# A decoder layer on eight cores: input order at the start, first attention scores inside the last mixer iteration, and the last scaling on VectorE

## What was changed

Three parts. **Start:** SP issues gn, then x1 as soon as x0 has landed, then the other constants; x2 as soon as x1 has landed, memT after x2, x3 after memT. POOL issues wk and idb after x0, wu, wv, wg after x1, wout after x2, and pooled_rows(0) comes behind that wait. n(1) moves ahead of iteration -1, and mem_norm into iteration 0 behind the folds. There are four `stg` tiles. **Attention:** the squares, sums and root of n2,0 and half of hmid(0) move into iteration 6; behind the loop s2(0, h) stand between o, ep and wo of block 7; make_B is cut in two with the sample norm between; hmid(1) and the normalisations are spread between the additions. **Tail:** VectorE scales all eight channels, one at a time between the last additions; POOL and ScalarE have no part in it.

```diff
@@ SP @@
             load_x(0)
-            for dst, src in ((gn, gains), (mask, c_mask), (invc, c_invcnt), (glag, gla_g), (psc, pscale), (wpf, w_poolT)):
+            e.dma_start(out=gn[:], in_=gains).then_inc(*S.dma("gn", 0))
             q.wait_ge(*S.at("x0", 0))
             load_x(1)
+            for dst, src in ((mask, c_mask), (invc, c_invcnt), (glag, gla_g), (psc, pscale), (wpf, w_poolT)):
+                e.dma_start(out=dst[:], in_=src).then_inc(*S.dma("consts", src.tensor.name))
             q.wait_ge(*S.at("x1", 0))
+            load_x(2)
+            q.wait_ge(*S.at("x2", 0))
             e.dma_start(out=memT[:], in_=memp).then_inc(*S.dma("memT", 0))
             q.wait_ge(*S.at("memT", 0))
-            load_x(2)
-            q.wait_ge(*S.at("x2", 0))
             load_x(3)
@@ POOL @@
             g_.wait_ge(*S.at("x0", 0))
             load(wk[:], wi_k, "w_k")
+            load(idb[:], c_ident, "w_id")
+            g_.wait_ge(*S.at("x1", 0))
             load(wu_[:], wi_u, "w_u")
             load(wv[:], wi_v, "w_v")
-            load(idb[:], c_ident, "w_id")
             load(wg[:], wi_g, "w_g")
...
+            g_.wait_ge(*S.at("x2", 0))
+            load(wout[:], w_out, "w_out")
             pooled_rows(0, range(4))
             keep_u(0)
-            g_.wait_ge(*S.at("w_g", 0))
-            load(wout[:], w_out, "w_out")
             load(wkm, w_km, "w_mk")
@@ TensorE @@
             z(0)
+            n(1)
...
                     for gi in range(4):
                         fold(gi, 0)
                         fold(gi, 1)
+                    mem_norm()
                 kt(nx)
+                if b == NBLK - 2:
+                    take(("n2", 0))
+                    sums(("n2", 0), sq2x, NB, range(4))
...
+            s2(0, 0)
             o(b, 0)
+            s2(0, 1)
             o(b, 1)
+            s2(0, 2)
+            s_ep()
             ep(b, 0)
             ep(b, 1)
-            take(("n2", 0))
-            sums(("n2", 0), sq2, NB, range(4))
-            s_ep()
+            ssum(0, 0)
+            s2(0, 3)
+            ssum(0, 1)
+            take(("n2", 1))
+            sums(("n2", 1), sq2, NB, range(4))
             for j in range(4):
                 wo(b, j)
             s_wo()
+            ssum(0, 2)
+            ssum(0, 3)
+            make_B(range(2))
+            s_norm_q()
+            make_B(range(2, 4))
+            s_q()
...
-            down(NP - 1, 4, range(0, 6))
+            down(NP - 1, 4, range(0, 3))
             ny(3)
-            down(NP - 1, 4, range(6, 8))
+            down(NP - 1, 4, range(3, 8))
             ny(4)
@@ ScalarE @@
+                if b == NBLK - 2:
+                    a.wait_ge(*S.at("ps_full", ("g", b, 1)))
+                    a.wait_ge(*S.at("ps_out_dve", ("wo", 1, 3)))
+                    sqr2(("n2", 0), 0, (0, 1), sq2x)
...
+                if b == NBLK - 2:
+                    a.wait_ge(*S.at("ps_out_dve", ("k", nx)))
+                    sqr2(("n2", 0), 0, (2, 3), sq2x)
                 v(nx, 0)
...
+            sqr2(("n2", 1), NB, (0, 1))
             state_bf(b, 0)
+            a.wait_ge(*S.at("pool_p", 0))
+            a.wait_ge(*S.at("pooled", (b, 3)))
+            exps(0, 0)
             osquare(b, 0)
+            exps(0, 1)
             osquare(b, 1)
+            exps(0, 2)
             ep(b, 0)
             ep(b, 1)
...
+            inverse(0, 0)
+            exps(0, 3)
+            inverse(0, 1)
+            sqr2(("n2", 1), NB, (2, 3))
+            root2(1)
+            inverse(0, 2)
+            a.wait_ge(*S.at("ps_out_dve", ("wo", 5, 3)))
+            sqr2(("n2", 2), 2 * NB, (0, 1))
...
+            inverse(0, 3)
             for kt in range(8):
                 ps = take(("B", kt, 1))
@@ VectorE @@
                 if b >= 0:
                     for j in range(3):
                         add_x(b, j)
+                if b == NBLK - 2:
+                    hmid(0, range(4))
                 if b + 2 < NBLK:
                     scan(b + 2)
                 if b >= 0:
                     add_x(b, 3)
...
             masked(b, 0)
             masked(b, 1)
+            hmid(0, range(4, 8))
             state(b, 0)
...
-            add_down(NP - 1, 4, range(0, 6))
-            y(3)
-            add_down(NP - 1, 4, range(6, 8))
+            add_down(NP - 1, 4, range(0, 4))
+            for c in range(4):
+                y(3, range(c, c + 1))
+                add_down(NP - 1, 4, range(c + 4, c + 5))
+            y(3, range(4, 8))
             y(4)
```

More of the change, by code:

```diff
@@ L196, in write_program @@
         memT = at("memT", [128, 8, 256], F32, 117504)
+        stg = row([(f"stg{i}", [128, 2, 256], F32) for i in range(4)], 125696)
         xbf = xT.bitcast(BF16)
@@ L342, in sync_program @@
                 q.wait_ge(*S.at(f"S_out{i % 2}", i))
[L343 to L344 removed]
+            for i in range(4):
+                q.wait_ge(*S.at(f"stg_out{i}", "mv"))
             for name in ("pool_s", "pool_p", "gla_p"):
@@ L574, in s_wo, with sums @@
                 i.then_inc(*S.inc("ps_full", "swo"))
+            def sums(key, sqb, n_, of):
+                ps = tile(key)
+                for qq in of:
+                    p.wait_ge(*S.at("sq2", (key, qq)))
+                    for c in range(2):
+                        i = e.matmul(ps[:, 0:n_], lhsT=ones_bf[:], rhs=sqb[qq % len(sqb)][:, c, 0:n_], start=qq == 0 and c == 0, stop=qq == 3 and c == 1)
+                    i.then_inc(*(S.inc("ps_full", key) if qq == 3 else S.inc("sq2_used", (key, qq))))
             p.wait_ge(*S.at("ones", 0))
@@ L646, in pe_program @@
                     s_norm()
-            def sums(key, sqb, n_, of):
-                ps = tile(key)
-                for qq in of:
-                    p.wait_ge(*S.at("sq2", (key, qq)))
-                    for c in range(2):
-                        i = e.matmul(ps[:, 0:n_], lhsT=ones_bf[:], rhs=sqb[qq % 2][:, c, 0:n_], start=qq == 0 and c == 0, stop=qq == 3 and c == 1)
-                    i.then_inc(*(S.inc("ps_full", key) if qq == 3 else S.inc("sq2_used", (key, qq))))
             def s2(b, h):
@@ L679, in out, with s_norm_q @@
                     *S.inc("ps_full", ("out", b, ct)))
-            def s_q():
+            def s_norm_q():
                 ps = take("nms")
@@ L820, in ny @@
                 ps = take(("ny", b))
-                for half in range(2):
-                    p.wait_ge(*S.at("sq4", (b, half)))
-                    for c in range(4):
-                        i = e.matmul(ps[:, 0:n_], lhsT=ones_bf[:], rhs=sq4[b][:, half * 4 + c, 0:n_], start=half == 0 and c == 0, stop=half == 1 and c == 3)
+                for c in range(8):
+                    p.wait_ge(*S.at("sq4", (b, c)))
+                    i = e.matmul(ps[:, 0:n_], lhsT=ones_bf[:], rhs=sq4[b][:, c, 0:n_], start=c == 0, stop=c == 7)
                 i.then_inc(*S.inc("ps_full", ("ny", b)))
@@ L1066, in act_program @@
                 if b == 2:
+                    for i in range(4):
+                        a.wait_ge(*S.at(f"stg_out{i}", "mv"))
+                        a.wait_ge(*S.at("mvT", i))
                     for i in range(1, 16, 2):
@@ L1439, in dve_program @@
                 kt(nx)
+                if b == 0:
+                    scale_rows("nm", 1, memT, mnT, rstd[:], "mnT", 0)
                 if ni > 2:
@@ L1448, in dve_program @@
                     add_x(b, 3)
-                if b == -1:
-                    scale_rows("nm", 1, memT, mnT, rstd[:], "mnT", 0)
                 if b == 0:
@@ L1531, in dve_program @@
             s_mix()
-            hmid(0)
-            for j in range(4):
-                add_x(b, j)
+            normalise(0, 0)
+            add_x(b, 0)
+            add_x(b, 1)
+            hmid(1, range(0, 2))
+            add_x(b, 2)
+            hmid(1, range(2, 4))
+            add_x(b, 3)
             v.wait_ge(*S.at("hT", "s"))
             add_s("swo")
-            hmid(1)
-            for hh in range(3):
-                normalise(0, hh)
+            normalise(0, 1)
             for kt_ in range(8):
@@ L1749, in pool_program @@
                     ffn_load(p_, j)
-            for b in range(5):
-                y_scale(b)
         with nc.Block() as block:
```

209 lines of the change are left out of this document (83 added, 126 removed).

## The computation

```
h = rmsnorm(x, norm_mix_g)
u, q, k, v, gate, f_low = split(h @ w_in)
pooled = trailing window means (2, 4, 8, 16) of u, minus u
pool_out = per-group linear map of pooled * pool_scale
log_f = log_sigmoid(f_low @ w_forget_up + b_forget) / 16
o, state = gla(q * dk**-0.5, k, v, log_f, state0)
mixed = concat(pool_out, rmsnorm(o, gla_norm_g) * silu(gate))
x = x + mixed @ w_out
mn = rmsnorm(mem, mem_norm_g); mk = mn @ w_km; mv = mn @ w_vm
hm = rmsnorm(x, norm_mem_g)
p = softmax((hm @ w_qm) . mk / 16)   # 4 heads of 256, 256 memory tokens
x = x + (p @ mv) @ w_om
hf = rmsnorm(x, norm_ffn_g)
x = x + relu(hf @ w_up)**2 @ w_down  # hidden width 4096
y = rmsnorm(x, norm_final_g)
```

## Where the time went without the edit

| | us |
|---|---|
| three runs | 1018.36, 1022.0, 1021.41 (median 1021.41) |
| profiled execution, device time | 1021.04 |
| its span, core 7 (the page) and core 5 | 1018.6 and 1019.1 |
| spans of all cores | 1005.4 to 1019.1 |
| TensorE busy in the page's span | 912.0 |

### Its profile

One profiled execution on the slowest core, in us unless ns is written; L12 is line 12 of the kernel. 1 busy time (PEld: TensorE's weight loads), 2 busy tenths in 40 slices (PEclk: granted clock), 3 DMA queues, 4 the chain that ended last, 5 costly groups with the idle time before them and its releaser, 6 DMA issues.

```text
span 1018.6 us, 17040 instructions; the slowest of 8 cores (1005.4 to 1019.1 us)
## 1 busy us (share of the span) xinstructions
PE 912.0 (90%) x5911; PEld 532.3 (52%) x5911; DVE 431.2 (42%) x965; ACT 463.2 (45%) x819; POOL 193.6 (19%) x246
## 2 busy tenths in 40 slices
PE   2468799998897879999989999999999999999993
PEld 1346677785575533333334555565566556555562
DVE  3235426746755454757474611112221112224444
ACT  2254344644544364666556334343325333345543
POOL 2067056256456100000001000000000000001112
PEclk9779899997989798999999999999999999999997
DMA  8758805301013913656568800440042200001112
GB/s 173 162 110 128 190 26 106 125 23 62 20 46 61 174 41 130 180 142 170 169 163 136 154 1 1 83 83 1 1 83 37 47 1 1 1 1 73 74 74 114
DMA packets 27890, 85.73 MB, mean 84 GB/s; under 512 B 4224, under 2 KB 12704, under 8 KB 22816
## 3 DMA queue, kind: packets, MB, share of 16 engines
q0 software_dynamic: 9280, 42.03, 23.6%
q1 hardware_dynamic: 18528, 42.63, 12.2%
HBM read 113.34 MB, written 13.34 MB: 124 GB/s over the span
## 4 chain that ended last, share of the span: by engine, by line
PE 80%; DMA 5%; DVE 5%; ACT 4%; issue 3%; POOL 1%; DVEq 0%; ACTq 0%; POOLq 0%; SPq 0%
PE ps L361 75%; DMA xT<-xp 4%; PE ps L655 1%; ACT sq L861 1%; DMA mk_p<-stg 1%; POOL rst L1650 1%; ACT ez L861 1%; PE ps L697 1%; DVE hT L1282 1%; PE ps L824 1%; ACT L861 1%; DVE cum L1302 1%; ACT rst L861 1%; DVE S L1282 0%; DVE mixO L1356 0%
## 5 line engine op out<-in xcount | busy, mean ns | idle before, releaser
L361 PE MATMUL ps<-hfT,wup 128*128 128x452 bf16 (+1 forms) x1280 | 227.4, 338 | 0.4 <-DVE hfT L1282 0.4
L361 PE MATMUL ps<-a,wdn 128*128 128x452 bf16 (+1 forms) x1280 | 227.6, 337 | 0.0
L1592 DVE TENSOR_TENSOR xT<-ps,xT 128x452 f32<-128x452 f32 (+1 forms) x160 | 93.8, 588 | 293.7 <-PE ps L361 293.7
L361 PEld LDWEIGHTS ps<-hfT,wup 128*128 128x128 bf16 x1280 | 124.9, 98 | 99.0 <-issue 0.9
L361 PEld LDWEIGHTS ps<-a,wdn 128*128 128x128 bf16 x1280 | 124.1, 97 | 100.3
L861 ACT ACTIVATE rr<-ps 128x452 f32<-128x452 f32 (+1 forms) x160 | 82.0, 513 | 204.7 <-PE ps L361 203.9
L861 ACT ACTIVATE a<-rr 128x452 bf16<-128x452 f32 (+1 forms) x160 | 87.5, 547 | 15.0 <-ACT rr L861 0.4
L361 PE MATMUL ps<-ex,B 128*128 128x512 bf16 x256 | 60.8, 380 | 0.6 <-DVE ex L1487 0.6
L361 PE MATMUL ps<-hm,A 128*128 128x512 bf16 x256 | 59.4, 387 | 0.0
L861 ACT ACTIVATE sq<-xT 128x1024 bf16<-128x1024 f32 (+1 forms) x40 | 47.0, 1213 | 13.5 <-DMA xT<-xp 13.5
L1282 DVE SCALAR_TENSOR_TENSOR junk<-Kt,qb 128x256 bf16<-128x256 f32 x128 | 45.6, 423 | 15.3 <-DMA Kt<-ck 10.2
(11 more groups left out here) (214 smaller groups left out, 1213.0 us busy)
## 6 DMA issues: line engine op xcount, KB each, us to landing
Kt<-ck SPq DMA_DIRECT2D x16, 1024.0 KB, 6.5
xT<-xp SPq DMA_DIRECT2D x8, 1024.0 KB, 8.4
Vb<-cv POOLq DMA_DIRECT2D x16, 512.0 KB, 7.7
wup<-w_up POOLq DMA_DIRECT2D x8, 1024.0 KB, 10.1
wdn<-w_down POOLq DMA_DIRECT2D x8, 1024.0 KB, 14.4
y_p<-yH SPq DMA_DIRECT2D x8, 904.0 KB, 3.6
wout<-w_out POOLq DMA_DIRECT2D x1, 2048.0 KB, 17.7
xT<-w_km POOLq DMA_DIRECT2D x1, 2048.0 KB, 30.6
```

The costliest lines, as they stand in the source:

```text
L361: i = e.matmul(out, lhsT=lhs[k], rhs=rhs[k], start=k == 0, stop=k == len(lhs) - 1)
L1592: e.tensor_tensor(out=xv, in0=ps[:, 0:n_], in1=xv, op=ALU.add).then_inc(*S.inc("ps_out_dve", ("dn", p_, b, ct)))
```

## Timing with the edit

Change in run time: -3.4%.

The changed kernel took 985.62 us (median of four runs, 983.59 to 986.67) against 1021.06 for the kernel before: ratio 0.9655, 95% interval 0.963 to 0.9679, or 35.4 us less. The forecast was 989. Some executions of these kernels are longer by 2% or more, with cores of one die at a lower granted clock; they are left out of every median here.

The account below looks back on a forecast made before the run. TensorE is busy nine tenths of the span, so only its idle or low-clock tenth could move: start 17.3, passage to attention 7.9, tail 6.3, sum 31.5 us off 1021.0, forecast 989 us, range 978 to 1000.

Parts of the forecast that it names:

- Steps (1) to (3): Start, loads: x1 lands at about 19.5 us, wg near 42.8, x2 at 44.5 to 48, taken as 45.5.
- Step (4): Start: POOL's pooled_rows(0), behind x2 and wout's issue, comes last, not TensorE; it begins at 46.3, ends at 63.9.
- Steps (5) to (7): Start: gates(0) near 73.0, 12.2 us earlier; memory norm in iteration 0 costs 0.9; four staging buffers save 6.0.
- Step (11): Passage to attention: TensorE idles 6.9 us for hm(0) ahead of s2(0,0), and the low clock behind it takes 2.4.
- (12): Passage: n2,1's last squares come behind ep(7), exps(0,3) and inverse(0,1); TensorE idles 3.9 us, loses 2.4 to the clock.
- (14): Passage: s_norm_q between B's halves removes waits of 1.8 and 2.3 us; broadcast ends at 383.4, stretch gains 7.9.
- (13): Passage: ScalarE takes its half of B's tiles only after inverses and squares, 2.6 us of stall; B ends at 375.6.
- (10): Passage, VectorE: hm(0) at 331.5, bounds 330 and 332.5, the upper with POOL's instructions there waited for in full.
- Steps (15) and (16): Tail: ny(3) after three tiles, scalings between additions, VectorE does all eight; last issue 1008.1 instead of 1014.4, 6.3 us.
- rival C: Cores such as 5 and 7 owe length to clock dips at 240 to 300 us, now spared: 980 us; chance 0.12.
- A: Rival: hm(0) replaces the removed waits and the low clock lasts; attention gives 0 to 3 us: 995 us; chance 0.17.
- B: Rival: x2 lands late, each us after 45.5 delaying pooled_rows(0); at 52, time is 995 to 996; chance 0.12.

Follow-up runs that it names:

- pool_first: Changed kernel with pooled_rows(0) and keep_u(0) ahead of GpSimd's wait for x2, wout issued behind them: 989.8 us, ratio 0.9665 to the kernel before.
- att_fold: att_all (hm_early plus three passage moves) with VectorE's fold copies ahead of mixed(0) and x2's square between gate_exp(1) and decays(1): 965.4 us, ratio 0.9465.
- u_order: Changed kernel with the old start order (loads, n(1) and mem_norm back) but four staging tiles: 993.7 us, ratio 0.9744 to the kernel before.
- u_stg: Changed kernel with two staging tiles and the old waits: 989.6 us, ratio 0.9704 to the kernel before.
- gg_late: Changed kernel with gain_gates(7) on GpSimd only behind hm(0); run for its trace: passage 54.0 us in the mean instead of 57.1.
- hm_early: Changed kernel with block 0's eight hm spread between block 6's additions on VectorE, gain_gates(7) behind hm(0): 982.5 us, ratio 0.9601 to the kernel before.

## Afterwards

### Why the prediction was right, and where it was wrong

**Steps (1) to (3), the loads.** x1 landed between 19.0 and 22.1 over the cores, where the bounds were 18.5 and 22. (The packets of the cast queue in the earlier trace rows are 7.3 KB in the mean, 0.61 MB over 83, and not 8; the sum does not use it.) x2 landed near 45 on four cores, where 45.5 was forecast, and at 40 to 42 on the other four, ahead of its lower bound. wg landed at 44.6 on core 7 and 48.8 on core 5, later than the 42.8. All three weights are issued only once x1 has landed, and the 3 us by which x1 differs between the cores became 6 at u(0,0) (30.1 to 36.5).

**Step (4) named the wrong bound.** "This, not TensorE, is what comes last" is the sentence that failed, and the prediction had named the test: u(1,0)'s copy does wait for TensorE. In its place stands a chain over three engines: wu, wv and wg land one after the other, g(0) and z(1) follow, then the scan on VectorE, decays and x2's square on ScalarE, n(2), u(1,0). It reached gates(0) at 73.0 in the mean of the cores, the very number of step (5). That agreement is luck, two chains of like length, and pool_first shows it: with GpSimd 5.9 us ahead, gates(0) came no sooner. That x2's square is a link of the chain is shown by att_fold, where n(2) follows g(0) 2.6 us sooner.

**Steps (5) to (7).** The order as a whole was put at 11.3 us; n(3) measured 10.6. The memory norm's matmuls took 1.91 us instead of 0.9, since they stand behind a wait of 3.70 at the lower clock. The staging tiles were put at 6.0 us at the mk copies and at nothing for the mv copies ("TensorE loses only 0.5 there"). Beside the old order they are worth 4.4 at mk and 1.7 at mv in the mean of the cores (the kernel before against u_order), beside the new one 1.5 and 0.1 (u_stg). So the size was nearly right for the kernel before, but the mv term was 1.7 and not nothing, and the two terms of the start are not independent: the new order alone takes away most of what the tiles cure.

**Steps (8) to (14), mixer to attention.** Put at 7.9 us, measured 10.0 in the mean and 11.2 on core 5, inside the bounds of 3 and 14. Step (11) was right within 0.8 us: idle 7.66 instead of 6.9, and the clock behind it took 2.1 instead of 2.4. The terms of (12) and (14) were mis-sized. The wait for n2,1's squares was 2.42 us instead of 3.9, the clock behind it took some 1.6 us (0.9 on the sums at 333.20, the rest on wo) instead of 2.4, the stalls of (13) were 2.2 instead of 2.6, and the third spell of low clock that the 7.1 us contain, some 2.3 of them, did not come: the sample queries ran in 3.62 us. These make 5.0 us for the better, against 0.5 of (11) for the worse. Core 5 gained 3.3 us more than forecast, which is 1.2 less than these terms give, and where those 1.2 went stays open. In (10) the loss to GpSimd was put at under the upper bound; gg_late shows that gain_gates was waited for in full, as that bound had it.

**Steps (15) and (16), tail.** Put at 6.3 us, measured 6.8; the order, 4.6 of it, is the mechanism that was named. Of the other 2.2 the contention has at least the 0.9 us of y(3)'s scalings; 0.9 came from squaring the last block in smaller pieces, which step (15) holds in its 2.2 us from the last addition to the root but does not name.

**The slowest core.** Core 5's mixer, n(3) to block 7, took 202.3 us before and 196.5 after, 5.8 us that no step had; the mean core gained 1.1 there. Of the 5.8 us 2.8 are the mv copies': n(3) to n(4) took 37.4 us before, with one copy waiting 4.0 us for mv_p and the granted clock at 0.93, and 34.6 after, at 1.00. The other 3.0 lie behind n(6), where the clock was 0.87 and 0.91 before and 0.91 and 0.97 after. They are rival C's mechanism, in part, and belong to no edit: in the kernels with four tiles single cores lie between 193.8 and 200.3 us in this stretch, and which cores are long changes from one execution to the next. What picks them stays open; no experiment was aimed at it.

**The sum.** 31.5 us were forecast and 35.4 measured. That it came so near is in part luck: the start gave 2.9 us less than its 17.3, the passage 2.1 more than its 7.9, and the mixer's 1.1 and the 4.6 by which the slowest core came nearer to the mean had no term.

Of the rivals, A and B did not come: hm(0) cost what the forecast said, and x2 was early rather than late. D and E had no sign in the trace.

### What to carry to other kernels

When an engine is found waiting, ask which chain ends last on every core, and test it by moving one of two chains that are near in length; a right time can hide a wrong bound. An instruction of GpSimd that runs "ahead of time" is not free when VectorE works beside it: put GpSimd's long operations where VectorE is idle. Two cures for one wait do not add up: undo each alone, and look at the one beside the other's old state too. And work which depends on nothing recent (the norm of a block finished long ago, copies held up in order behind a wait) belongs into the waits: such moves were worth 20 us here (985.6 to 965.4), after a change that had already taken 35.

### What the runs showed of the hardware

- Two VectorE scans of 128x256 took 1.27 us with GpSimd quiet, 1.73 beside its short pooling operations, and 4.01 beside two issues of weight loads and a 128x1024 multiplication. On the six cores of pool_first where a scan ran into this multiplication, the scan ended 0.55 to 0.56 us behind its end. The issues alone cost nothing on core 0, where each scan had begun before the issue beside it.
- The blocking goes both ways: in hm_early GpSimd's scaling of 128x256, 0.85 us elsewhere, took 1.10 and 1.36 beside VectorE's hm.
- TensorE's granted clock fell behind idle spells of 7.66, 2.53 and 2.42 us in this passage (0.52, 0.69 and 0.57 in the 4 us that hold or follow them) and not behind ones of 1.99, 1.60 and 0.81. Behind one of 2.40 us it fell on core 3 of the changed kernel (0.60) and not on core 5 of hm_early (1.00), and in the kernel before it fell behind one of 1.78 (0.64). The length of the wait alone does not settle it.
